# Modulation sums over a row turned by DVE, and the last expert's second weights loaded by column halves

### What is the reference?

```python
D_MODEL, SEQ, DEPTH, N_EXPERTS, D_EXPERT = 1024, 256, 2, 16, 1024

def adaln(cond, w, b):                       # w: (1024, 6144) for each layer, float32
    m = jax.nn.silu(cond) @ w + b
    return m.reshape(cond.shape[:-1] + (1, 6, D_MODEL))

def ec_moe(h, w_router, w_gate, w_up, w_down):
    ...
    a = jax.nn.silu(jnp.einsum('becd,edf->becf', xs, w_gate)) * jnp.einsum('becd,edf->becf', xs, w_up)
    out = jnp.einsum('becf,efd->becd', a, w_down) * gate[..., None].astype(h.dtype)
    ...                                      # rows of out added back at their tokens

for i in range(DEPTH):                       # first block
    m_lat = adaln(c, w_mod[i], b_mod[i])     # layer 0 also adaln(c_ctx, ...)
    ...
    x = x + m_lat[..., 2, :] * y
    h = modulate(x, g_norm2[i], m_lat[..., 3, :], m_lat[..., 4, :])
    x = x + m_lat[..., 5, :] * ec_moe(h, w_router[i], w_exp_gate[i], w_exp_up[i], w_exp_down[i])
```

### Which lines change?

The matrix that adds the four parts (`pick`) becomes 32 columns wide and is now the stationary operand. DVE turns the PSUM bank in blocks of 32x32 into the SBUF row, for all 24 blocks (ScalarE copies none of them any more), and the small matmuls, two or four for a block, multiply `pick` with the first two entries of each turned group. Of the last expert of each layer, the second weights come as two halves of the columns rather than of the rows; product, scaling, combining and the addition to x go by those halves. Long parts that only rename are left out.

```diff
-        v.tensor_reduce(S.pick, S.ident.rearrange("p (j c) -> p c j", j=4)[:, 0:2, :], AX, ALU.add).then_inc(*E.up("mod_dve", "pick"))
+        v.tensor_reduce(S.pick, S.ident.rearrange("p (j c) -> p c j", j=4), AX, ALU.add).then_inc(*E.up("mod_dve", "pick"))
...
     def pe_sums(self, e, n):
...
+        second, p0, nk, na = self.form(n)
+        ps, row = S.B.of("mod", n), S.PR[:, n % 2, :].rearrange("p (k a r) -> p a k r", k=nk, a=na)
+        for a in range(na):
+            p = p0 + 32 * a
+            ins = e.matmul(ps[p:p + 32, 0:2 * nk], S.pick, row[:, a, :, 0:2], start=True, stop=True, skip_group_check=True)
+        ins.then_inc(*E.up("mod_pe", "turned", n))
+    def form(self, n):
         blk = self.blocks[n][1]
-        ps, row = S.B.of("mod", n), S.PR[:, n % 2, :]
-        if blk in self.SECOND:
-            h = HALF[blk % 2]
-            for k in range(8):
-                ins = e.matmul(ps[h, 2 * k:2 * k + 2], every8(row, k), S.pick, start=True, stop=True, skip_group_check=True)
-        else:
-            for q in range(4):
-                ins = e.matmul(ps[:, 2 * q:2 * q + 2], row[:, 128 * q:128 * q + 128], S.pick, start=True, stop=True, skip_group_check=True)
-        ins.then_inc(*E.up("mod_pe", "turned", n))
+        return (True, 64 * (blk % 2), 8, 2) if blk in self.SECOND else (False, 0, 4, 4)
+    def dve_row(self, v, w, n):
+        S, E = self.S, self.S.E
+        second = self.form(n)[0]
+        w.wait_ge(E.at("mod_pe", "product", n), E.at("mod_pe", "turned", n - 2) if n > 1 else None)
+        ps = S.B.of("mod", n)
+        v.transpose(S.PR[:, n % 2, :], ps.rearrange("p (c k) -> p k c", k=8) if second else ps).then_inc(*E.up("mod_dve", "row", n))
...
-        w.wait_ge(E.at("mod_pe", "product", n), E.at("mod_pe", "turned", n - 2) if n > 1 else None)
-        v.tensor_copy(S.PR[:, n % 2, :], S.B.of("mod", n)).then_inc(*E.up("mod_dve", "row", n))
+        self.dve_row(v, w, n)
...
-                w.wait_ge(E.at("mod_act", "row", n))
+                w.wait_ge(E.at("mod_dve", "row", n))
...
     def dve_rest(self, v, w):
...
+            if at < len(rest):
+                self.dve_row(v, w, rest[at][0])
             if at:
                 self.dve_column(v, w, rest[at - 1][0])
...
     def act_rest(self, a, w):
...
-        for n, _ in self.rest():
-            w.wait_ge(E.at("mod_pe", "product", n), E.at("mod_pe", "turned", n - 2))
-            a.activation(S.PR[:, n % 2, :], S.B.of("mod", n), ACT.Copy).then_inc(*E.up("mod_act", "row", n))
+        for _ in self.rest():
...
     def sp(self, sp, w, i):
...
-            for hk in range(2):
-                sp_neighbours(S, sp, w, self.SLOTS, ("w_exp_down", i, n, hk), S.I["w_exp_down"][i, n], 4 * hk)
+            for part in range(2):
+                if n < 15:
+                    sp_neighbours(S, sp, w, self.SLOTS, ("w_exp_down", i, n, part), S.I["w_exp_down"][i, n], 4 * part)
+                else:
+                    self.sp_half(sp, w, i, part)
+    def sp_half(self, sp, w, i, hf):
+        S, name = self.S, ("w_exp_down", i, 15, hf)
+        s, earlier, sem = S.R.take(self.SLOTS, name)
+        w.wait_ge(S.E.at("used", earlier))
+        sp.dma_start(s.rearrange("p (k n) -> p k n", k=8), S.I["w_exp_down"][i, 15].rearrange("(p k) n -> p k n", k=8)[:, :, 512 * hf:512 * hf + 512]).then_inc(
+            *S.E.up(sem, by=16))
+        S.E.alias(sem, "loaded", name)
...
     def pe(self, e, w, i):
...
+            for hk in range(2 if n < 15 else 0):
...
-        self.pe_combine(e, w, i, 15)
+        for hf in range(2):
+            load = ("w_exp_down", i, 15, hf)
+            W = S.R.of(load).rearrange("p (k n) -> p k n", k=8)
+            w.wait_ge(S.R.loaded(load), E.at("moe_dve", "at", i, 15), E.at("moe_dve", "os", i, 14))
+            for kk in range(8):
+                j = kk % 4
+                ins = e.matmul(self.O[hf][32 * j:32 * j + 32, :], self.AT[:, kk, :], W[:, kk, :], start=kk < 4, stop=kk > 3, skip_group_check=True)
+            ins.then_inc(*E.up("moe_pe", "down", i, 15, hf))
+            E.alias("moe_pe", "used", load)
+            w.wait_ge(E.at("moe_dve", "os", i, 15, hf))
+            for t in range(2):
+                ins = e.matmul(self.Y[:, 2 * t + hf, :], self.GR[:, 15, t * 128:(t + 1) * 128], self.OS[:, hf * 512:(hf + 1) * 512],
+                               start=False, stop=True, skip_group_check=True)
+            ins.then_inc(*E.up("moe_pe", "comb", i, 15, hf))
...
     def dve(self, v, w, i):
...
+            if n == 15:
+                break
...
-        w.wait_ge(E.at("moe_pe", "comb", i, 15))
-        for t in range(2):
-            for hf in range(2):
-                sl = slice(512 * hf, 512 * hf + 512)
-                ins = v.tensor_tensor(S.X[:, t, sl], S.X[:, t, sl], self.Y[:, 2 * t + hf, :], ALU.add)
-            ins.then_inc(*E.up("moe_dve", "x", i, t))
+        for hf in range(2):
+            sl = slice(512 * hf, 512 * hf + 512)
+            w.wait_ge(E.at("moe_pe", "down", i, 15, hf), E.at("moe_pe", "comb", i, 14))
+            v.tensor_tensor(self.OS[:, sl], self.O[hf], S.gate[:, 1, sl], ALU.mult).then_inc(*E.up("moe_dve", "os", i, 15, hf))
+            w.wait_ge(E.at("moe_pe", "comb", i, 15, hf))
+            for t in range(2):
+                v.tensor_tensor(S.X[:, t, sl], S.X[:, t, sl], self.Y[:, 2 * t + hf, :], ALU.add).then_inc(
+                    *E.up("moe_dve", "x" if hf else "x0", i, t))
```

More of the change, by code:

```diff
@@ L334, in __init__ @@
         self.sc = M.take("sc", 8, 32)
-        self.pick = M.take("pick", 8)[:, 0:2]
+        self.pick = M.take("pick", 32)
         self.rconst = M.take("rconst", 2, 16)
@@ L1856, in pe @@
                 E.alias("moe_pe", "used", load)
-        self.pe_combine(e, w, i, 15)
+        for hf in range(2):
[12 more added lines that the diff above has]
+            ins.then_inc(*E.up("moe_pe", "comb", i, 15, hf))
         for b in range(8):
-            B.freed[b] = (("moe_dve", "act", i, 15) if b < 2 else ("moe_dve", "os", i, 15) if b < 4 else ("moe_dve", "x", i, 1),)
+            B.freed[b] = (("moe_dve", "act", i, 15) if b < 2 else ("moe_dve", "os", i, 15, b % 2) if b < 4 else ("moe_dve", "x", i, 1),)
     def x_of(self, i, t):
@@ L1876, in pe_combine @@
                 ins = e.matmul(self.Y[:, 2 * t + hf, :], self.GR[:, n, t * 128:(t + 1) * 128], self.OS[:, hf * 512:(hf + 1) * 512],
-                               start=n == 0, stop=n == 15, skip_group_check=True)
+                               start=n == 0, stop=False, skip_group_check=True)
         ins.then_inc(*E.up("moe_pe", "comb", i, n))
```

### What did one profiled run look like?

One profiled execution on the slowest core, in us unless ns is written; L12 is line 12 of the kernel. 1 busy time (PEld: TensorE's weight loads), 2 busy tenths in 40 slices (PEclk: granted clock), 3 DMA queues, 4 the chain that ended last, 5 costly groups with the idle time before them and its releaser, 6 DMA issues.

```text
span 2634.6 us, 36363 instructions
## 1 busy us (share of the span) xinstructions
PE 2165.1 (82%) x16438; PEld 1558.9 (59%) x16438; DVE 895.1 (34%) x1295; ACT 762.1 (29%) x1153; POOL 104.6 (4%) x140
## 2 busy tenths in 40 slices
PE   5999975666668866666669997787999999998999
PEld 3775652222223622222239976676997997976997
DVE  4643330000002300000035445464544544445543
ACT  3434320000001200000034434234544444355542
POOL 2100000000000000000001100000110110000010
PEclk8999878888889888888889999898999999999999
DMA  7369579999999399999975542203555555544542
GB/s 271 128 238 369 220 302 425 427 427 427 427 427 380 129 428 428 427 427 427 428 290 180 180 159 78 97 28 111 183 185 168 192 177 185 191 160 132 179 162 111
DMA packets 196443, 679.30 MB, mean 258 GB/s; under 512 B 7952, under 2 KB 101296, under 8 KB 171456
## 3 DMA queue, kind: packets, MB, share of 16 engines
q1 hardware_dynamic: 191744, 664.49, 64.9%
q0 software_dynamic: 2496, 7.24, 0.8%
q10 hardware_dynamic: 2048, 5.24, 0.5%
HBM read 675.90 MB, written 1.05 MB: 257 GB/s over the span
## 4 chain that ended last, share of the span: by engine, by line
PE 57%; DMA 32%; DVE 6%; ACT 4%; issue 1%; SPq 1%; ACTq 0%; DVEq 0%
PE ps L253 42%; DMA ring<-in_w_exp_down 11%; DMA ring<-in_w_exp_gate 9%; DMA ring<-in_w_exp_up 9%; PE ps L2508 2%; PE ps L1840 2%; PE ps L786 2%; DVE ring_r L683 2%; PE ps L1853 1%; PE ps L616 1%; DMA ring<-in_w_mod 1%; ACT ring_r L674 1%; ACT seam_SQ L486 1%; PE ps L625 1%; PE ps L626 1%
## 5 line engine op out<-in xcount | busy, mean ns | idle before, releaser
L253 PE MATMUL ps<-HH,ring_r 128*128 128x256 f32 x2720 | 541.5, 284 | 16.2 <-ACT dif_KT L2983 6.2
L253 PEld LDWEIGHTS ps<-HH,ring_r 128*128 128x128 f32 x2720 | 439.9, 191 | 19.9 <-ACT dif_KT L2983 6.4
L1840 PE MATMUL ps<-ring,XS 128*32 128x256 f32 x4096 | 289.5, 433 | 158.4 <-DMA ring<-in_w_exp_gate 119.2
L683 DVE TENSOR_TENSOR ring_r<-ring,ring_r 128x2048 fp32r<-128x2048 f32 (+2 forms) x152 | 326.1, 2186 | 200.8 <-ACT ring_r L674 200.6
L1840 PEld LDWEIGHTS ps<-ring,XS 128*32 128x32 f32 x4096 | 136.6, 121 | 338.3 <-DMA ring<-in_w_exp_gate 174.8
L253 PE MATMUL ps<-HL,ring_r 128*128 128x256 f32 x1136 | 321.6, 283 | 0.0
L674 ACT ACTIVATE ring_r<-ring 128x2048 fp32r<-128x2048 f32 (+2 forms) x152 | 268.7, 1819 | 166.3 <-PE ps L253 95.0
L1853 PE MATMUL ps<-ring,AT 128*32 128x512 f32 x1024 | 176.9, 828 | 156.5 <-DMA ring<-in_w_exp_down 146.8
L2022 ACT ACTIVATE SG<-ps 128x256 f32<-128x256 f32 x32 | 12.3, 384 | 827.1 <-PE ps L1840 826.8
L253 PEld LDWEIGHTS ps<-HL,ring_r 128*128 128x128 f32 x1136 | 217.2, 191 | 0.7 <-issue 0.5
L1853 PEld LDWEIGHTS ps<-ring,AT 128*32 128x32 f32 x1024 | 33.5, 131 | 271.8 <-DMA ring<-in_w_exp_down 200.1
(11 more groups left out here) (519 smaller groups left out, 2953.2 us busy)
## 6 DMA issues: line engine op xcount, KB each, us to landing
ring<-in_w_exp_gate SPq DMA_DIRECT2D x64, 2048.0 KB, 35.9
ring<-in_w_exp_up SPq DMA_DIRECT2D x64, 2048.0 KB, 36.1
ring<-in_w_exp_down SPq DMA_DIRECT2D x64, 2048.0 KB, 36.7
ring<-in_ffn_wgu SPq DMA_DIRECT2D x88, 1024.0 KB, 7.7
ring<-in_w_mod SPq DMA_DIRECT2D x24, 2048.0 KB, 12.1
ring<-in_ffn_wd SPq DMA_DIRECT2D x20, 2048.0 KB, 7.9
ring<-in_odd_w_in SPq DMA_DIRECT2D x12, 2048.0 KB, 7.9
ring<-in_even_w_in SPq DMA_DIRECT2D x6, 2048.0 KB, 8.2
```

What stands on the lines that cost most here:

```text
L253: ins = e.matmul(out, l, r, start=start and i == 0, stop=stop and i == n - 1, skip_group_check=True)
L683: v.tensor_tensor(lo[:, c], s[:, c], hi[:, c].bitcast(F32), ALU.subtract).then_inc(*E.up("split_dve", name, q))
L1840: ins = e.matmul(self.GU[which][32 * j:32 * j + 32, :], self.XS[:, 4 * hk + k, 32 * n:32 * n + 32], W[:, k, 256 * j:256 * j + 256], start= ...
```

### How fast was the old version?

| | |
|---|---|
| time, median of 3 | 2628.84 us (2621.23 to 2633.64) |
| profiled execution, its own time | 2636.41 us |
| span of the profiled execution | 2634.6 us |
| TensorE matmul busy | 2165.1 us, 82% |
| VectorE (DVE) busy | 895.1 us, 34% |
| ScalarE (ACT) busy | 762.1 us, 29% |
| read from HBM | 675.90 MB |
| chain that ended last | PE 57%, DMA 32%, DVE 6%, ACT 4% |

### What did the forecast say?

TensorE and the DMA queues were taken as equally full in the lane and attention stage, so weight loads cap the gain: 12 + 3.6 us takes 2628.8 to about 2613 us, 8 times in 10 between 2603 and 2626.

### What happened to the run time?

About level: a run takes 0.45% less time than it did.

The changed kernel takes 2618.49 us (median of 20 executions, 2608.72 to 2623.74) against 2628.55 us for the kernel before (20 executions). The ratio is 0.9955, 95% interval 0.9942 to 0.9967, so 8.7 to 15.2 us less, 11.8 in the middle; the two medians lie 10.1 us apart. Its profiled execution took 2623.14 us, with a span of 2621.3 us (2634.6 before).

The account below looks back on a forecast made before the run.

Parts of the forecast that it names:

- The work that goes: Lane and attention stage: about 22 of 30 us of TensorE's sums go, 8 us left; DVE takes over the row copy.
- The turn's estimate: Lane and attention stage: 1.3 us on DVE per block turn, which fits as DVE is at most half busy.
- Where the gain ends: Lane and attention stage: DMA queues are as full as TensorE, which must wait for weights, so 22 us is not the gain.
- The size of that cap: Lane and attention stage: the last block lands near 257 us, so the last product can move up by about 13 us.
- The stage's gain: Lane and attention stage: 12 us, from 13, another 1 for small sums, and 2 given back by waits and later turns.
- The way to the end: Expert stages start from the lane and attention stage's end, so its 12 us gain should reach the kernel's end.
- The column halves: End of each expert stage: half of scaling and combining hidden, about 1.5 us taken back; 1.8 us per layer, 3.6 in all.

### Why was the prediction right in direction and range, and too large?

The main cause of the measured outcome: the modulation's sums, the small products that turn each block's row into columns and add its four parts, no longer hold TensorE, whose work had set the length of the lane and attention stage; now the loads of the modulation weights set it. In the profile, the sums went from 30.0 us of TensorE time to 4.8 us, and TensorE then waited 18.8 us for those loads. The last of them landed at 263.8 us before and at 262.8 us after; the product that uses it started 7.3 us after the landing before, and 0.1 us after it now. With the modulation part alone the kernel took 2617.84 us, as little as with the whole change (2618.49 us, from 2628.55). With the new sums repeated until they held TensorE 25.3 us, with 8.0 us of gaps among them, it took 2628.72 us, as before.

- The work that goes. Forecast: 22 of 30 us of TensorE time, with 8 us left and turns of 1.3 us on DVE, which was taken to be at most half busy. Measured: 25.2 us went, 4.8 are left, and a turn took 0.717 us, about what the copy of a bank of the same size took on DVE before (0.691 us). The turn's estimate had doubled the 0.65 us of a 128x256 turn, which was too high. DVE was busy up to 0.55 of a window of 10 us before, a little more than half; it went from 49.3 to 67.8 of the 121 us from 164 to 285 us, so the turns fitted.
- Where the gain ends. Forecast: the loads, as full as TensorE, cap it, so 22 us is not the gain. This held. With half of the bytes loaded the changed kernel took 2599.35 us and started the expert products 18.9 us earlier, of which 14.2 us are idle time of TensorE that went; the kernel before, with half of the bytes, started them at 370.0 us, no earlier than two other traces of the old sums would have it (366.8 and 372.9 us).
- The size of that cap. Forecast: the last block lands near 257 us and the last product moves up by 13 us, from the window of 255 to 265 us, in which the transfers slackened. This term was too large: the block landed at 262.8 us and the product moved up by 8.2 us. The kernel before could have told it: its own last load landed at 263.8 us, 7.3 us ahead of the product. So could the window: 265 GB/s over 10 us are 6.9 us of transfers at 386 GB/s, which reach to about 262 us.
- The stage's gain. Forecast: 12 us, made of the 13, 1 more for the small sums behind the last product, and 2 taken back by waits and later turns. The two profiles show 12.8 us at the output products, but by other terms: 8.2 us to the last product, 1.3 us for that product and its sums, and 3.3 us in the work between them and the output products (266.27 to 282.85 us instead of 275.70 to 295.62 us), which ran at a granted clock of 1.00 instead of 0.84. The forecast had no term for the clock, so that it came this close in the two profiles is luck.
- The base of that gain. The one profile of before was a long example of its stage. Three traces with the old sums (the kernel before; the same with half of the modulation's bytes; the column halves without the new sums) start the expert products at 372.9, 370.0 and 366.8 us, mean 369.9; three with the new sums (the whole change; the modulation part alone; the whole change with each small product repeated four or nine times) at 360.2, 359.3 and 358.3 us, mean 359.2. By these the gain is 10.6 us, 5.9 of them up to the last product, and with three traces a side it is uncertain by some us. In the stretch from the last product to the output products the old sums took 24.6, 24.5 and 20.2 us at granted clocks of 0.80, 0.80 and 0.98, the new ones 18.8 to 20.2 us at 0.92 to 1.00. Whether TensorE's waits gave the new kernel its higher clock there, no run here separates.
- The way to the end. Forecast: the expert stages start from this stage's end, so the gain reaches the end. It did: from the first expert's second products to the final scaling of x it took 979 to 985 us in all eight traces.
- The column halves. Forecast: 1.8 us in each layer, 3.6 in all. This is the term that did not show in the time: alone the halves gave a ratio of 0.9989 (0.9969 to 1.0009), and leaving them out of the change cost nothing that can be measured. In layer 0 the two profiles show 2.0 us, but with the old order products and combining took 2.6 us less at a full clock than at a granted clock of 0.65 to 0.68, so one pair proves little. Over all eight traces, layer 0 took 442.5 to 445.1 us from the first expert's second products to the start of the next stage with the old ends, and 440.5 to 443.1 us with the halves: the two groups overlap. In layer 1 something else stands behind them, below. Over both layers, the stretch of the expert stages lasts 983.6 us on average with the old ends (984.8, 984.5, 981.6) and 980.9 us with the halves (981.5, 981.5, 981.3, 979.1, 981.0); the 2.7 us between them are of the size of the differences inside each group, and stay open.

Layer 1's end in the changed kernel, as a timeline (start us, us, engine, line, operation):

```profile
1334.50 3.71 ACT L674 ACTIVATE ring_r<-ring 128x2048 fp32r<-128x2048 f32 x2 [24.07 <-DMA ring<-in_ffn_wgu]
...
1335.61 1.28 DVE L1984 TENSOR_TENSOR X<-X,ps 128x512 f32<-128x512 f32 x2 [2.08 <-PE ps L1888]
1336.82 2.28 DVE L683 TENSOR_TENSOR ring_r<-ring,ring_r 128x2048 fp32r<-128x2048 f32 x1
1338.23 1.28 ACT L2187 ACT_TABLE_LOAD   x1
...
1339.82 1.06 ACT L363 ACTIVATE fin_junk<-X 128x1024 f32<-128x1024 f32 x1
...
1341.39 0.17 DVE L2198 RECIPROCAL fin_stat<-fin_stat 128x1 f32<-128x1 f32 x1 [2.30 <-ACT fin_stat L365]
```

x is complete at 1336.9 us, but ScalarE, in its own fixed order, first converts the next block's weights, which landed at 1334.5 us, and loads a table; it begins the norm of x at 1339.8 us. In the kernel before, x came at 1355.3 us with its first rows done about 1354.1, and ScalarE was ready at the same time:

```profile
1352.61 1.28 ACT L2150 ACT_TABLE_LOAD   x1
1352.85 2.48 DVE L1947 TENSOR_TENSOR X<-X,ps 128x512 f32<-128x512 f32 x4 [5.18 <-PE ps L1876]
...
1354.20 1.06 ACT L363 ACTIVATE fin_junk<-X 128x1024 f32<-128x1024 f32 x1
...
1355.25 2.28 DVE L683 TENSOR_TENSOR ring_r<-ring,ring_r 128x2048 fp32r<-128x2048 f32 x1
...
1357.45 0.16 DVE L2161 RECIPROCAL fin_stat<-fin_stat 128x1 f32<-128x1 f32 x1
```

So between these two profiles an earlier x in layer 1 is worth only what DVE gains by having its own conversion (2.28 us) behind it sooner: the reciprocal follows ScalarE at once in the changed kernel, and in the kernel before it waited for that conversion until 1357.45 us. With the modulation part alone, and so with the old ends, ScalarE came last too: x was complete at 1337.5 us and the norm began at 1339.0 us. The prediction followed the chain to the residual add and did not ask what ScalarE does next.

The sum forecast 15.6 us less; 10.6 us of the stage, and nothing or little of the 3.6 us, agrees with the measured 8.7 to 15.2 us less. So the time fell into the stated range with the right cap named, but with its size taken too large and the rest of the stage's gain unforeseen. A gain of over 0.5% had been given 0.57 and one within 0.5% 0.37; the measured 0.45% (0.33 to 0.58%) is the second, with an interval that reaches both.

### What carries over to other kernels?

Before counting the time that an edit takes off the busiest engine, look for what runs at the same pace beside it: here the weights of a block arrived every 5.4 us (2.10 MB at 386 GB/s) and TensorE used them every 5.6 us (19 steps in 106.8 us), so 25 us of work taken off were worth about 11. The time at which the last load lands before the change says how far the work behind it can move up: here 263.8 us, 7.3 us ahead of its use. Work put back in steps shows both sides of such a balance: with the new sums repeated so that they held TensorE 7 us longer nothing was lost (2616.54 us), and with 25.3 us of sums and 8.0 us of gaps the whole gain was gone (2628.72 us). And take a stage that one engine fills from several executions before calling its length a base.

### What did the runs show of the hardware?

- In the lane and attention stage of the kernel before, TensorE's granted clock was 1.00 (2.4 GHz) in half of the windows of 10 us, and 0.50 (1.2 GHz) in some stretches, as from 272 to 278 us, with TensorE busy throughout. From 164 to 285 us it averaged 0.90, 0.96 and 0.97 in three traces with the old sums (the second with half of the modulation's bytes), and from its first modulation product to the output products the stage lasted 131.4, 125.8 and 123.7 us. With the loads setting the pace it averaged 0.93, 0.93 and 0.97 (the third with the small products repeated), and the stage lasted 117.8, 118.0 and 119.5 us: a stage that waits for transfers hides the clock.
- The small products of 32 columns overlap so far that a repetition of a block's four products cost about 0.125 us of TensorE and one of two products 0.08 us (6.0 us for 12 blocks at four, 5.8 us for 8 blocks at nine repetitions).
- The loads of the modulation, in runs of 2 KB, moved 386 to 387 GB/s in windows of 10 us, while the expert stages, with runs of 16 KB, moved 427 to 428 GB/s in most slices of the profile's page. The Trainium skill ("DMA: Bandwidth & Descriptors", Measured (HBM→SBUF, 128 partitions, SWDGE, issued from GpSimd)) has 425 GB/s for 16 MB. The expert stages, with loads of 2 MB issued by SyncE, agree with it at 427 to 428 GB/s; the loads of the modulation stayed below it. Whether the run's length or the pitch of the rows made the difference, no run here tells.
